# A gated linear attention branch interleaved with its dense tiles in a two-block transformer kernel

## The edit

The barriers and stages of GLA go. One function, gla_branch, takes 40 tiles in one stream: 8 of the second attention's branch product ("p"), 8 half tiles for the output gate ("og") and 8 for the values ("v"), both with tokens on partitions, 8 of the last merge gate ("m"), 8 of GLA's branch product ("b"). The gate's preparation goes between the quarters of the tiles "og" and "v", the 16 chunks of the scan between the quarters of the tiles "m". GLA's low-rank input, keys and queries (9 tiles) are made in the second attention in place of the last merge gate, written to device memory and read back; the attention then has 17 dense tiles, where it had 16. The scan's output has tokens on partitions: a read of the state is one matmul of 256 columns per head, where it was two of 32 columns; the state has three buffers, and the products for two chunks are made together. The sums of squares for the norm come from ScalarE's accumulator in place of matmuls with ones, and the finished output is transposed on TensorE. The functions gated_product, gla_prepare, gla_scan, gla_finish and gla_jobs are removed.

```diff
-            "turned": 64, "laid": 64, "outed": 64, "kept": 8}
+NSA_TILES = 2 * KD + 1
...
+def plan_spilled(w, w_in):
+    view = w_in.rearrange("(k p) f -> p k f", p=P)
+    plan_merge(w, w_in, 1)
+    w.pieces(view, [(0, GLA_LR, 16)])
+    for col in (GLA_K, GLA_Q):
+        for k in range(4):
+            w.column(view, col + k * P)
 
...
+            mm.then_inc(s["d_outed"].sem, 1)
+        for k in range(4 * N):
+            dense(k // 4, k % 4)
             if k < U:
-                dense(k // 4, k % 4)
                 score(k)
...
+GLA_TILES = [("p", k, 0) for k in range(KD)] + [("og", i, half) for i in range(4) for half in range(2)] + \
+    [("v", i, half) for i in range(4) for half in range(2)] + [("m", k, 0) for k in range(KD)] + [("b", k, 0) for k in range(KD)]
+def plan_gla(w, w_in, w_nsa, w_gla):
+    view = w_in.rearrange("(k p) f -> p k f", p=P)
+    plan_product_by_heads(w, w_nsa)
+    for kind, i, half in GLA_TILES:
+        if kind in ("og", "v"):
+            w.half(view, (GLA_OG if kind == "og" else GLA_V) + i * 2 * P, half)
+    plan_merge(w, w_in, 2)
+    plan_product(w, w_gla)
...
+    step_at = {k: 2 * (k // 3) + k % 3 for k in range(24) if k % 3 < 2}
...
+        for k in range(KD):
+            sp.dma_start(m.gates[:, k, :], spilled[k]).then_inc(s["gates_in"].sem, 16)
+        sp.dma_start(m.lr[:, :], spilled[KD, 0:16, :]).then_inc(s["loaded"].sem, 16)
+        for k in range(4):
+            sp.dma_start(m.k[:, k, :], spilled[KD + 1 + k]).then_inc(s["loaded"].sem, 16)
+            sp.dma_start(m.q[:, k, :], spilled[KD + 5 + k]).then_inc(s["loaded"].sem, 16)
...
+        def dense(d, q):
+            kind, i, half = GLA_TILES[d]
+            t = t0 + d
+            if q == 0:
+                w.ready(pe, t)
+            if kind in ("og", "v"):
+                if half == 0 and q % 2 == 0:
+                    pe.wait_ge(*bank_free(d, q // 2))
+                hi, lo = w.wide(w.hi, t), w.wide(w.lo, t)
+                for k in range(4):
+                    for n, (wt, low) in enumerate(((hi, 0), (hi, 1), (lo, 0))):
+                        mm = pe.matmul(ps[:, q // 2, (q % 2) * 2 * P:(q % 2 + 1) * 2 * P],
+                                       (c.h_hi, c.h_lo)[low][:, 4 * half + k, q * P:(q + 1) * P], wt[:, k, :],
+                                       start=(half == 0 and q % 2 == 0 and k == 0 and n == 0), stop=(half == 1 and k == 3 and n == 2),
+                                       skip_group_check=True)
+            else:
+                if q == 0 and kind == "m":
+                    pe.wait_ge(*bank_free(d, d % 2))
+                elif q == 0 and i >= 2:
+                    pe.wait_ge(c.up_out.sem, ub + i - 1 + (KD if kind == "b" else 0))
+                elif q == 0 and kind == "b":
+                    pe.wait_ge(c.gate_out.sem, gb + KD - 1 + i)
+                src = {"p": (m.p_hi, m.p_lo), "m": (c.h_hi, c.h_lo), "b": (m.y_hi, m.y_lo)}[kind]
+                for k in (2 * q, 2 * q + 1):
+                    if i == 0 and kind in ("p", "b"):
+                        pe.wait_ge(c.s_low.sem, lb + k + 1 + (KD if kind == "b" else 0))
+                    for n, (wt, low) in enumerate(w.passes(t, k)):
+                        mm = pe.matmul(ps[:, d % 2, :], wt, src[low][:, k, :], start=(k == 0 and n == 0),
+                                       stop=(k == KD - 1 and n == 2))
+            if q == 3:
+                w.used_by(mm, t)
...
+        def update(j):
+            if j == 0:
+                pe.wait_ge(*s["k_kept"].at(4))
+                pe.wait_ge(*c.token_out.at(4 * len(pairs)))
+            else:
+                pe.wait_ge(*s["stepped"].at(j))
+            for h in range(G_HEADS):
+                for n in (j, j + 1):
+                    t, b = n // 4, G_CHUNK * (n % 4)
+                    mm = pe.matmul(state_product(n, h), m.k_end_t[b:b + 32, t, h, :], m.v[b:b + 32, t, h * G_DV:(h + 1) * G_DV],
+                                   start=True, stop=True)
+            mm.then_inc(s["updated"].sem, 1)
+        def within(t):
+            if t == 0:
+                pe.wait_ge(*s["masked"].at(4))
+            else:
+                pe.wait_ge(*s["o_kept"].at(t))
+            for h in range(G_HEADS):
+                pe.matmul(output(h), m.att[:, t, h, :], m.v[:, t, h * G_DV:(h + 1) * G_DV], start=(h % 2 == 0), stop=False,
+                          skip_group_check=True)
+        def read(j):
+            pe.wait_ge(*(s["stepped"].at(j) if j else s["zeroed"].at(1)))
+            b = G_CHUNK * (j % 4)
+            for h in range(G_HEADS):
+                mm = pe.matmul(output(h)[b:b + 32, :], m.q[:, h, j * G_CHUNK:(j + 1) * G_CHUNK], m.state[j % 3][:, h, :],
+                               start=False, stop=True, skip_group_check=True)
+            mm.then_inc(s["read"].sem, 1)
...
+        for d in range(len(GLA_TILES)):
+            for q in range(4):
+                if (d, q) == (first["b"], 0):
+                    turn_y(6)
+                    turn_y(7)
+                dense(d, q)
+                if (d, q) == (8, 0):
+                    gate_inputs()
+                if d == 18:
+                    turn_k(q)
+                if d == 20:
+                    scores(q)
+                k = 4 * (d - first["m"]) + q
+                if k in step_at:
+                    j = step_at[k]
+                    if j % 4 == 0:
+                        within(j // 4)
+                    if j % 2 == 0:
+                        update(j)
+                    read(j)
+                if d == first["b"] - 1 and q >= 1:
+                    turn_y(2 * q - 2)
+                    turn_y(2 * q - 1)
...
+        def squares(t):
+            act.wait_ge(*s["read"].at(4 * t + 4))
+            if t:
+                act.wait_ge(*s["y_made"].at(t))
+            act.activation(m.o[:, :, :].rearrange("p (b e) n -> p b (e n)", b=2), ps[:, O:O + 2, :], ACT.Copy)\
+                .then_inc(s["o_kept"].sem, 1)
+            for h in range(G_HEADS):
+                act.drain()
+                act.activation(m.junk[t][:, :], m.o[:, h, :], ACT.Square, accum_out=m.sums[:, t, h:h + 1])
             act.drain()
...
+            act.activation(m.sums[:, t, :], m.sums[:, t, :], ACT.Sqrt, scale=1.0 / G_DV, bias=c.eps[:, :])\
+                .then_inc(s["rooted"].sem, 1)
...
+        def step(j):
+            dve.wait_ge(*s["updated"].at(j // 2 + 1))
+            if j >= 2:
+                dve.wait_ge(*s["read"].at(j - 1))
+            dve.drain()
             for h in range(G_HEADS):
...
+                ins = dve.scalar_tensor_tensor(out=m.state[(j + 1) % 3][:, h, :], in0=m.state[j % 3][:, h, :],
+                                               scalar=m.decay[:, h, j:j + 1], in1=state_product(j, h), op0=ALU.mult, op1=ALU.add)
+            ins.then_inc(s["stepped"].sem, 1)
+        def finish(t):
+            dve.wait_ge(*s["rooted"].at(t + 1))
+            dve.wait_ge(*s["silued"].at(1))
+            dve.reciprocal(m.sums[:, t, :], m.sums[:, t, :])
+            dve.drain()
             for h in range(G_HEADS):
...
+                part = m.og[:, t, h * G_DV:(h + 1) * G_DV]
+                ins = dve.scalar_tensor_tensor(out=part, in0=m.o[:, h, :], scalar=m.sums[:, t, h:h + 1], in1=part,
+                                               op0=ALU.mult, op1=ALU.mult)
+            ins.then_inc(s["y_made"].sem, 1)
...
-        with a.scope():
-            a.sb("q", [P, 12, SEQ])
-            gated_product(nc, c, n.q, gates[0:KD], merged, a, Arena(nc, above, above + KD * SEQ * 4))
-        with a.scope():
-            g = Gla(a.sb)
-            params = [(g.wa2[:, :], W["gla_wa2"]), (g.ba[:, :], W["gla_ba"].rearrange("(k p) -> p k", p=P)),
-                      (g.gain[:, :], W["gla_norm"].rearrange("(k p) -> p k", p=P))]
-            project(nc, c, gla_jobs(g), None, params)
-            nc.all_engine_barrier()
-            Stage.arenas = (Arena(nc, c.ring, c.work), a)
-            with Stage(nc):
-                g.k_end, g.k_end_t = room("k_end", [P, 4, SEQ]), room("k_end_t", [P, TT, 4, P])
-                g.decay = room("decay", [P, 4, G_CHUNKS])
-                gla_prepare(nc, c, g)
-                gla_scan(nc, c, g, y)
-                gla_finish(nc, c, g, y, y)
-        w.limit = limits[1]
+        gla_branch(nc, c, n.q, merged, W, gates)
         ub = c.up_out.n
-        gated_product(nc, c, y, gates[KD:], merged, a, a)
...
-                if m in (2, 3):
-                    pe.wait_ge(c.up_out.sem, ub + KD - 3 + m)
-            post_norm(nc, c, (t0, KD, c.h_hi, c.h_lo, ready, range(KD), free), scratch_n, mixed, g0 + 1, g0 + 2)
+                if m < 2:
+                    pe.wait_ge(c.up_out.sem, ub - 1 + m)
+            post_norm(nc, c, (t0, KD, c.h_hi, c.h_lo, ready, (2, 3, 4, 5, 6, 7, 0, 1), free), scratch_n, mixed, g0 + 1, g0 + 2)
...
-    plan_merge(w, w_in, 1)
-    plan_merge(w, w_in, 2)
-    plan_product_by_heads(w, W["w_branch"][1])
-    plan_project(w, w_in, gla_jobs())
```

(165 more changed lines are left out.)

331 lines of the change are left out of this document (144 added, 187 removed).

## The program it belongs to

```python
# hybrid_layer (x: 512 tokens x 1024)
h = rms_norm_2(x, norm_g[0])
proj = h @ w_in          # split: lru, nsa, gla_q, gla_k, gla_v, gla_og, gla_lr, merge_logit
y_a = rglru_mixer(...)
y_b = nsa_mixer(...)
y_c = gla_mixer(gla_q, gla_k, gla_v, gla_og, gla_lr, gla_wa2, gla_ba, gla_norm)
gates = sigmoid(merge_logit)                       # three gates of 1024 columns
merged = gates[0]*(y_a @ w_branch[0]) + gates[1]*(y_b @ w_branch[1]) + gates[2]*(y_c @ w_branch[2])
x = x + rms_norm_2(merged @ w_out, norm_g[1])

# gla_mixer: 4 heads, key dim 128, value dim 256, chunks of 32 tokens
log_alpha = log_sigmoid(lr @ wa2 + ba) / 16
b = cumsum(log_alpha within the chunk)
q_t = q * 128**-0.5 * exp(b); k_t = k * exp(-b)
k_end = k * exp(b_last - b); decay = exp(b_last)
o_intra = causal(q_t @ k_t^T) @ v                  # per chunk
# over the 16 chunks in order:
o_inter = q_t @ state; state = state * decay + k_end^T @ v
y = rms_norm_2(o_intra + o_inter, norm_g) * silu(og)
```

## The kernel as it stood

| what | value |
|---|---|
| time, median of 3 runs | 3769.65 us (3767.9 to 3772.89) |
| the profiled execution | 3770.92 us, span 3769.2 us |
| TensorE matmuls busy | 3482.2 us (92%) |
| TensorE weight loads busy | 2828.6 us (75%) |
| VectorE busy | 1218.8 us (32%) |
| ScalarE busy | 1239.5 us (33%) |
| GpSimd busy | 1414.7 us (38%) |

### Its profile

How to read it: one execution, slowest core, us unless ns; L and a number is a source line. 1 busy time by engine, 2 the same in 40 slices (tenths; PEclk the granted TensorE clock), 3 DMA queues, 4 the chain that set the end, 5 groups by cost and what they waited for, 6 DMA issues and landing times. The chain is left out here.

```text
span 3769.2 us, 41481 instructions
## 1 busy us (share of the span) xinstructions
PE 3482.2 (92%) x16848; PEld 2828.6 (75%) x16848; DVE 1218.8 (32%) x2054; ACT 1239.5 (33%) x1847; POOL 1414.7 (38%) x637
## 2 busy tenths in 40 slices
PE   7999998999999999989999999967999969679997
PEld 5888777888888887868888877865667858458886
DVE  4220743422022205544221274114552022442211
ACT  3231533523233324444322343103553220343322
POOL 5444421544454444214444546401113400444443
PEclk9999998999999999989999999977999965789998
DMA  6333211233233323112333323423224200313321
GB/s 121 95 95 96 84 51 34 79 100 96 95 95 96 101 95 85 56 34 68 101 97 99 102 71 97 99 67 89 80 65 110 74 0 1 104 53 101 101 95 51
DMA packets 484569, 304.71 MB, mean 81 GB/s; under 512 B 78296, under 2 KB 457464, under 8 KB 484380
## 3 DMA queue, kind: packets, MB, share of 16 engines
q1 hardware_dynamic: 473320, 302.02, 28.0%
q10 hardware_dynamic: 11060, 0.04, 0.2%
HBM read 295.64 MB, written 6.38 MB: 80 GB/s over the span
## 5 line engine op out<-in xcount | busy, mean ns | idle before, releaser
L237 POOL TENSOR_TENSOR w_lo<-w_raw,w_hi 128x1024 fp32r<-128x1024 f32 x518 | 1271.8, 2457 | 2083.4 <-ACT w_hi L229 2083.1
L229 ACT ACTIVATE w_hi<-w_raw 128x1024 fp32r<-128x1024 f32 x518 | 544.2, 1054 | 1129.3 <-PE ps L550 517.7
L550 PE MATMUL ps<-h_hi,w_hi 128*128 128x512 f32 x2216 | 875.8, 395 | 42.8 <-DVE h_lo L442 34.6
L550 PE MATMUL ps<-h_hi,w_lo 128*128 128x512 f32 x2216 | 866.4, 391 | 0.0
L550 PE MATMUL ps<-h_lo,w_hi 128*128 128x512 f32 x2216 | 866.2, 391 | 0.0
L550 PEld LDWEIGHTS ps<-h_hi,w_hi 128*128 128x128 f32 x2216 | 418.2, 189 | 146.0 <-DVE h_lo L442 24.7
L550 PEld LDWEIGHTS ps<-h_lo,w_hi 128*128 128x128 f32 x2216 | 418.8, 189 | 88.4 <-issue 3.4
L550 PEld LDWEIGHTS ps<-h_hi,w_lo 128*128 128x128 f32 x2216 | 418.4, 189 | 88.1
L568 PE MATMUL ps<-a_hi,w_hi 128*128 128x512 f32 x800 | 311.2, 389 | 0.0
L568 PE MATMUL ps<-a_lo,w_hi 128*128 128x512 f32 x800 | 311.2, 389 | 0.0
L568 PE MATMUL ps<-a_hi,w_lo 128*128 128x512 f32 x800 | 311.2, 389 | 0.0
(11 more groups left out here) (436 smaller groups left out, 4913.4 us busy)
## 6 DMA issues: line engine op xcount, KB each, us to landing
w_raw<-in_w_in_dram SPq DMA_DIRECT2D x128, 512.0 KB, 3.8
w_raw<-in_ffn_w_gate_dram SPq DMA_DIRECT2D x88, 512.0 KB, 3.7
w_raw<-in_ffn_w_up_dram SPq DMA_DIRECT2D x88, 512.0 KB, 3.7
w_raw<-in_ffn_w_down_dram SPq DMA_DIRECT2D x88, 512.0 KB, 3.4
w_raw<-in_w_ffn_in_dram SPq DMA_DIRECT2D x44, 512.0 KB, 3.7
w_raw<-in_w_out_dram SPq DMA_DIRECT2D x24, 512.0 KB, 3.5
w_raw<-in_w_ffn_out_dram SPq DMA_DIRECT2D x22, 512.0 KB, 3.6
w_raw<-in_w_branch_dram SPq DMA_DIRECT2D x16, 512.0 KB, 4.3
```

Of the source, the lines that this page charges most:

```text
L229: act.activation(self.hi[:, s, :, :], self.raw[:, s, :, :], ACT.Copy).then_inc(self.halved[s], 1)
L237: pool.tensor_tensor(self.lo[:, s, :, :], self.raw[:, s, :, :], self.hi[:, s, :, :].bitcast(F32), ALU.subtract)\
L550: mm = pe.matmul(out, w, (c.h_hi, c.h_lo)[low][:, k, :], start=(k == 0 and i == 0), stop=(k == KD - 1 and i == 2))
```

## Forecast, written ahead of the run

TensorE at full clock was taken to bound the dense tiles around the change. Removing 215 us and adding 57, 18, 3.5, 6 and 5 gave -125 us, so 3645 us, between 3618 and 3690.

## Measured

New time over old: 0.9624, so faster.

The changed kernel takes 3628.76 us (median of 4 runs, 3624.36 to 3629.48) against 3768.78 us for the kernel before on the same chip: a ratio of 0.9624, 95% interval 0.9608 to 0.9641, so 140 us less. The profiled execution of the kernel after has a span of 3627.1 us, 142 us less than that of the kernel before.

A forecast was written before the change was run, and what follows sets the result against it.

The forecast's parts named there:

- The removed stretch: GLA from gate inputs at 3039.4 to its last product near 3254: 215 us without dense work, all removed from the path.
- State products and reads: In GLA's scan: 128 records each of state products and reads, some 0.22 us per record at full clock, 57 us back.
- The rest of what came back: In GLA's branch: scores, masked products, transposes and gate inputs add about 18 us of TensorE work among dense tiles.
- Waits for ScalarE at og: In the output gate's half tiles: TensorE waits some 6 us more for ScalarE to empty banks.
- The 5 us for splitting and starting up: In GLA's branch: splitting y and starting up may show 5 us.
- the attention's extra tile: In the second attention: one dense tile more, 5 us, offset by one fewer in the branch, -5 us.
- TensorE bounds the scan: In the scan: TensorE's work counts; VectorE's four operations for a chunk should hide behind reads and a quarter tile.
- The clock: In GLA's branch: dense quarters between steps make half clock unlikely; 32-row state products were the feared cause, about 3940 us throughout.
- The forecast's price for a scan at half clock: In the scan alone: half clock costs about 100 us, still a gain, about 3745 us; held unlikely.

## Review

### Why the prediction was right in its sum, and what it had wrong

The forecast was 3645 us, 3618 to 3690; measured were 3628.76 us. It counted 215 us of GLA without dense work as removed and 90 us as coming back, a gain of 125 us; the gain was 140 us.

**The main cause.** GLA's stages take far less time in their new form even where no dense tile hides them; about 113 of the 140 us came from that, and about 27 us from the interleaving. Running the scan in one piece and not between dense quarters took 3630 us, with the finish unhidden as well 3637 us; waiting for the whole preparation, with the rest unchanged, took 3647 us. The 18 us for the preparation and the 9 us for scan and finish make 27 us that interleaving gives; some 4 us may have to be added, as part of a dense tile still ran beside the preparation. The other 113 us are the difference, and come from the new form of the stages and from the barriers and lent memory that went with the old one. The sum is an estimate, since no run had preparation, scan and finish unhidden together. The largest part is the scan: 124.3 us at a granted clock of 0.55 before (with 7 us of scores in it), 55.9 us at 1.00 in one piece after. Two of its changes were undone alone: reads of the state in two matmuls of 32 columns again cost the scan in one piece 33 us, and state products made chunk by chunk again cost the interleaved kernel 11 us. The next part is the finish: 43 us before, and 10.8 us where it is unhidden after.

**The removed stretch (right in its sum).** The forecast took 215 us without dense work out of the path. From the gate inputs at 3039.4 to the last product at 3246.2 there were 206.8 us, and that product, starting at half clock and waiting for its split source, took 51 us in place of 42.7. Together that is the 215 us of the forecast. Its reading that all of it holds no dense work was off by 8 us: it placed the product's start at 3254, reckoned back at full clock from the end.

**State products and reads (mis-sized, the main error).** The forecast gave 0.22 us to each of 256 records, 57 us. They took 46.6 us: reads 30.6 us, products 16.0 us, 0.125 us a record. A read record cost 0.24 us, near the forecast; the error lies in the products. The products of two chunks lie in different groups of 32 rows and overlap, which the forecast did not have: issued chunk by chunk they covered 23.7 us (0.185 us a record) and the kernel took 3640 us. This term explains 10 of the 16 us by which the forecast missed.

**The rest of what came back (near).** Masked products 7.5, scores 4.2, transposes of the output 4.0, gate inputs 3.7 and transposes of k_end 2.4 us make 21.8 us, slightly more than the 18 us allowed. Waits for ScalarE at og took 4.1 us for 6. The 5 us for splitting and starting up hardly showed: half of the transposed output is split while the last "m" tile runs, and TensorE went from the last transpose to GLA's product without a wait. With the state products these terms account for about 13 of the 16 us. Before the branch, the attention's extra tile cost 4.8 us (the branch product starts at 2852.9, where it was 2849.3, with the attention's first dense tile 1.2 us earlier), as forecast.

**TensorE bounds the scan (right).** The forecast counted TensorE's work alone and took VectorE's state steps as hidden. With the reads of the state made for one head of four they cost 9.9 us in place of 30.6, and the kernel took 22 us less. The steps are nearly hidden even without dense tiles between them: with the scan in one piece TensorE was busy for 52.56 of 55.90 us.

**The clock (outcome right, reason incomplete).** The forecast trusted the dense quarters between the steps to keep the clock. They can: with the reads in the old form, two matmuls of 32 columns, the interleaved kernel took 3632 us. But they are not needed: with reads of 256 columns the scan in one piece kept the clock at 1.00. With short reads and without dense quarters it fell to 0.58, and the kernel took 3663 us. Both of these kernels make the state products for two chunks together, so between them it is the form of the reads that decides. The forecast blamed the 32-row state products for the old scan's half clock, and no run refutes that for the old scan: with 128 filler matmuls in the old preparation the clock was 1.00 when the old scan began (after a wait of 3.0 us), fell to 0.50 within its first 2 us, came back and fell again at 3089.1, while the first short read started at 3092.1; what had run by then were state products made chunk by chunk, masked products and scores. That kernel took 3768 us as before, so the idle time ahead of the scan was not what kept it slow. The forecast's price for a scan at half clock, about 100 us, was not met by a run: the scan in one piece lost 33 us at 0.58, and no run had the dense tiles around the scan at half clock too.

**What stays open.** The contributions of barriers, of the refilling of the ring and of the old finish's reciprocals were not separated by runs. Neither was what loses the clock in the old scan: no run had long reads in one piece with state products made chunk by chunk, and none told the columns of the short reads from their larger weights. The trace of the kernel before has four reciprocals of 512 columns at 3.35 us each and a wait of 26.4 us of ScalarE for the first weights after the stages; the kernel after has four of 4 columns at 0.17 us.

### What to carry to other kernels

Before interleaving a serial stage with dense work, see what the stage would cost by itself in a better form: here the form (matmuls of 256 columns in place of 32, pairs of 32-row products side by side, norms with tokens on partitions, no barriers, all of it together) gave some 113 of 140 us and the hiding some 27. A stage with TensorE "busy" in every window can still run at half clock; read the granted clock beside the busy time, and where it is low, try longer matmuls or dense ones between them: in the new scan one of the two was enough. Count what waits and what works separately, since only the waiting part of a chain can be hidden: of 39 us of preparation TensorE waited 28.6, and in the new form hiding the chain gave 18.

### What the runs showed of the hardware that was not expected

The clock can be low although the profile shows TensorE busy. In the scan in one piece, with reads of 32 columns (weights of 128 x 128), it was busy 86.16 of 89.50 us at a clock of 0.58; with reads of 256 columns (weights of 128 x 32) it was busy 52.56 of 55.90 us at 1.00. In the old scan the clock fell with no such read yet issued, while state products of 32 rows ran. Between dense tiles, at or near full clock, both forms of the reads cost about the same, 31.6 and 30.6 us.

Two fp32 matmuls of 32 rows in different groups of rows took 0.125 us a record when they were neighbours and 0.185 us when the neighbour was in the same group. The Trainium skill, "TensorE: Matmul & The Clock Gate", in the section on why this matters for your kernels, says that matmuls sliced at different multiples of 32 partitions run at the same time in the array. This trace agrees, with a factor of 1.48 for pairs (23.7 over 16.0 us).

VectorE's scan over the decays took longer beside GpSimd's work. It is the same instruction four times, in the kernel before with GpSimd idle and in the kernel after with w_lo being made on GpSimd (groups of VectorE: busy us, mean ns, idle before; then minimum, median and maximum in ns):

```profile
L2832 DVE TENSOR_TENSOR_SCAN b<-scanone,x 128x512 f32<-128x512 f32 x4 | 4.6, 1206 | 0.1
```

```profile
L3053 DVE TENSOR_TENSOR_SCAN gb<-scanone,gx 128x512 f32<-128x512 f32 x4 | 10.9, 2795 | 0.1
...
L3053 DVE TENSOR_TENSOR_SCAN gb<-scanone,gx x4: 1194/3310/3367, 2925.2 to 2934.9; 128x512 f32<-128x512 f32 x4
```

The Trainium skill, "Advanced Engine Details and Errata", in the section on GPSIMD details, says that GpSimd shares a read and a write interface with VectorE and conflicts with instructions that have two inputs in SBUF, as the scan has. This trace agrees with it: 2795 ns for 1206, and within the four, three took 3.3 us while the fourth, which started in a gap of GpSimd, took 1.19 us. Where VectorE had started first it was not slowed, and GpSimd was: at 2949.4 a VectorE product of 2048 columns took 2.28 us as in the kernel before, and the w_lo that started during it took 3.99 us, where the median is 2.41 us. It cost nothing here, because dense tiles hide the preparation; in the kernel that waits for the preparation, GpSimd is idle at that point and the four took 4.57 us again.
